# Eight raw and four split expert-weight pieces in place of six and five

**Profile.** How to read it: one execution, slowest core, us unless ns; L and a number is a source line. 1 busy time by engine, 2 the same in 40 slices (tenths; PEclk the granted TensorE clock), 3 DMA queues, 4 the chain that set the end, 5 groups by cost and what they waited for, 6 DMA issues and landing times. The chain is left out here.

```text
span 2633.4 us, 42344 instructions
## 1 busy us (share of the span) xinstructions
PE 2267.8 (86%) x17219; PEld 1955.9 (74%) x17219; DVE 1417.6 (54%) x1995; ACT 1029.8 (39%) x1666; POOL 334.8 (13%) x353
## 2 busy tenths in 40 slices
PE   6997787988899999998994869879599898899992
PEld 4985565778899999998983657779376666687782
DVE  5566556775522222235566665764356565645546
ACT  4232135674422122214331356752344454534433
POOL 0045333001000000000164323010200000000002
PEclk8999798999899999998997998989799999999996
DMA  5332763901222223112305700011557877756653
GB/s 215 98 87 32 208 220 129 333 1 56 73 81 65 72 80 81 56 50 74 89 20 127 211 22 1 1 41 47 210 184 252 272 246 255 270 181 202 207 178 148
DMA packets 370850, 340.78 MB, mean 129 GB/s; under 512 B 90593, under 2 KB 339887, under 8 KB 369647
## 3 DMA queue, kind: packets, MB, share of 16 engines
q1 hardware_dynamic: 354447, 279.26, 34.8%
q10 hardware_dynamic: 11520, 41.95, 4.9%
q0 software_dynamic: 4704, 17.04, 1.6%
HBM read 287.42 MB, written 50.79 MB: 128 GB/s over the span
## 5 line engine op out<-in xcount | busy, mean ns | idle before, releaser
L2799 DVE TENSOR_TENSOR w_lo<-w_raw,w_hi 128x2048 fp32r<-128x2048 f32 (+1 forms) x138 | 306.2, 2229 | 125.0 <-ACT w_hi L2639 124.7
L2639 ACT CAST w_hi<-w_raw 128x2048 fp32r<-128x2048 f32 (+1 forms) x138 | 254.7, 1855 | 8.9 <-PE ps L2571 6.1
L2539 PE MATMUL ps<-w_hi,h_hi 128*128 128x512 f32 (+1 forms) x528 | 205.9, 390 | 32.2 <-DVE w_lo L2799 32.2
L2539 PE MATMUL ps<-w_lo,h_hi 128*128 128x512 f32 (+1 forms) x528 | 200.1, 379 | 0.0
L2539 PE MATMUL ps<-w_hi,h_lo 128*128 128x512 f32 (+1 forms) x528 | 199.8, 378 | 0.0
L3079 PE MATMUL ps<-ffn_h_hi,w_hi_ffn 128*128 128x320 f32 x704 | 161.5, 311 | 5.5 <-DVE ffn_h_lo L379 4.2
L3079 PE MATMUL ps<-ffn_h_lo,w_hi_ffn 128*128 128x320 f32 x704 | 161.2, 310 | 0.0
L3079 PE MATMUL ps<-ffn_h_hi,w_lo_ffn 128*128 128x320 f32 x704 | 161.1, 310 | 0.0
L1850 DVE TENSOR_TENSOR p_lo<-ps,p_hi 128x512 fp32r<-128x512 f32 (+1 forms) x196 | 123.4, 630 | 52.2 <-ACT p_hi L1922 47.9
L2539 PEld LDWEIGHTS ps<-w_hi,h_hi 128*128 128x128 f32 x528 | 101.5, 192 | 63.3 <-issue 26.5
L1922 ACT CAST p_hi<-ps 128x512 fp32r<-128x512 f32 (+1 forms) x196 | 106.3, 543 | 88.6 <-PE ps L1739 88.3
(11 more groups left out here) (488 smaller groups left out, 5445.9 us busy)
## 6 DMA issues: line engine op xcount, KB each, us to landing
w_raw<-in_moe_w_gu SPq DMA_DIRECT2D x186, 512.0 KB, 4.9
w_raw<-in_moe_w_down SPq DMA_DIRECT2D x41, 1024.0 KB, 5.4
G_decay<-in_ada_w ACTq DMA_DIRECT2D x54, 512.0 KB, 4.8
w_ahead<-in_ffn_w_gu SPq DMA_DIRECT2D x44, 512.0 KB, 5.2
slots_h<-tm SPq DMA_DIRECT2D x14, 1024.0 KB, 11.2
slots_y<-tm SPq DMA_DIRECT2D x13, 1024.0 KB, 11.5
w_ahead<-in_ffn_w_down SPq DMA_DIRECT2D x16, 704.0 KB, 4.7
oA<-in_ada_w ACTq DMA_DIRECT2D x20, 512.0 KB, 4.9
```

What stands on the lines that cost most here:

```text
L2539: mm = pe.matmul(ps[:, bank, 0:2 * columns(u)], x[:, k, tile * P:(tile + 1) * P], gate_up(wt, u, k), start=(k == 0 and n == 0), stop=(k == ...
L2639: act.copy(part(whi, n), raw_piece(n)).then_inc(s["w_hi"], 1)
L2799: dve.tensor_tensor(part(wlo, n), raw_piece(n), part(whi, n).bitcast(F32), ALU.subtract).then_inc(s["w_lo"], 1)
```

**Starting point.**

| what | value |
|---|---|
| median of three runs | 2634.58 us |
| profiled execution: time, span | 2635.11 us, 2633.4 us |
| TensorE (PE) busy | 2267.8 us, 86% |
| VectorE (DVE) busy | 1417.6 us, 54% |
| ScalarE (ACT) busy | 1029.8 us, 39% |
| VectorE subtraction into `wlo`, 138 times | 2229 ns each |
| ScalarE rounding into `whi`, 138 times | 1855 ns each |

**Computes.**

```python
def moe_swiglu(h, router, w_gu, w_down):          # h: 640 x 1024 in all
    hf = h.reshape(B * T, D)
    logits = (hf @ router).astype(jnp.float32)
    top_v, top_i = lax.top_k(logits, 2)
    wts = jax.nn.softmax(top_v, axis=-1)
    gate = jnp.sum(jax.nn.one_hot(top_i, 8) * wts[..., None], axis=-2)
    g, u = jnp.split(jnp.einsum('nd,edf->nef', hf, w_gu), 2, axis=-1)   # w_gu: 8 x 1024 x 2816
    act = jax.nn.silu(g) * u * gate[..., None]
    return jnp.einsum('nef,efd->nd', act, w_down)                       # w_down: 8 x 1408 x 1024
...
x = x + g_f * f
```

**Change tried.** Two constants of the slot scheme change; the memory is the same, 16 pieces (6 + 2x5 before, 8 + 2x4 after). All slot numbers, last users and wait counts follow from them by the formulas above.

```diff
         ORDER += [("d", NU - 1, 0)]
         NP = len(ORDER)
-        RAW, HL = 6, 5
+        RAW, HL = 8, 4
         raw_slot = [n % RAW for n in range(NP)]
         incs = [32 if kind == "g" else 16 for kind, _, _ in ORDER]
         landed = [sum(incs[m] for m in range(n + 1) if raw_slot[m] == raw_slot[n]) for n in range(NP)]
```

**Forecast.** TensorE was taken to bound the rounds, with losses at round boundaries: 7 + 24 + 8 + 5 + 3 + 5 = 52 us, less a little for overlap, giving 2682 us, slower, with a range of 2658 to 2706 us.

**After the run.** The edit cost 1.7% of the run time.

The changed kernel takes 2680.3 us (median of four, 2679.68 to 2688.77) beside 2636.94 us for the kernel before in the same comparison: a ratio of 1.0171, 95% interval 1.0147 to 1.0196. It is slower.

A forecast was written before the change was run, and what follows sets the result against it.

The forecast's parts named there:

- the rounds are set by TensorE: Inside the expert rounds: TensorE sets the pace, busy 80.89 of 82 us in a 192-row round, 96.35 of 100 in a 256-row one.
- deeper raw slots have little to give: Within rounds: of TensorE's 32.2 us of waits for split pieces, none is a load that came late.
- four split slots suffice within a round: Within a round: no loss from four split slots, as pieces are split only after the product that frees theirs.
- a 192-row round after another starts 7 us late: Boundary between two 192-row rounds: piece 0 lands some 5.5 us after the last down product; start about 7 us late.
- each 128-row round costs 12 us: The two 128-row rounds: late start for load and splits, plus a stretch with nothing fetched ahead; 12 us each, 24 together.
- a stretch for want of fetched pieces: Within a 128-row round: with nothing fetched ahead, its 17 MB at 293 GB/s lengthen it, as part of the 12 us.
- the 8.5 that the load and the splits were to cost: Start of a 128-row round: load plus 1.90 and 2.29 us of split; begins near 2069.7 instead of 2061.19 us.
- each 128-row round is followed by 4 us: Boundary after each 128-row round: 4 us lost, 8 us in the sum.
- the last two 256-row rounds start 2.5 us late each: Boundaries before the last two 256-row rounds: 2.5 us lost at each, 5 us in the sum.
- the two additional first loads cost 3 us: Start of the expert stage: extra initial loads beside the token scatter cost 3 us.
- the end costs 5 us: End of the stage: eight fetched pieces and a later split delay the last store, 5 us.
- the predicted sum: Whole change: 7 + 24 + 8 + 5 + 3 + 5 = 52 us, less a little where waits overlap.

**Why the prediction was right.**

The expert stage works in rounds of 192, 192, 128, 192, 128 and three times 256 rows, and each round brings its weights as numbered pieces through raw slots, where they land, and split slots, where their high and low parts stand. The main cause is one shared raw slot. A round has 17 pieces, and 17 leaves 1 when divided by 8, so the last piece of a round and the first of the next share raw slot 0. SyncE loads in order, so the next round's first piece, and the seven behind it, wait until the last piece has been split, and in 192-row rounds multiplied. Putting that sharing alone into the old kernel, with six raw and five split slots, lengthened the expert stage by 779.0 - 747.7 = 31.3 us and the kernel to 2667.71 us. The second cause is the same accident among the split slots, as 17 also leaves 1 when divided by 4: with the raw sharing removed and the split sharing left, the kernel took 2664.62 us and the rounds were 19.1 us longer than before. With both removed, but still eight raw and four split slots, they took 685.0 us against 684.9, and the kernel 2640.4 us against 2634.84. The two overlap: together they cost the rounds 42.8 us, not 31.1 (the raw sharing alone) + 19.1 = 50.2.

The prediction was 2682 us, and 2680.3 was measured. Point by point:

- That the rounds are set by TensorE and deeper raw slots have little to give: right. Eight raw and four split slots without shared ones left TensorE's waits for split pieces at 31.3 us, before 32.2.
- That four split slots suffice within a round: right. The rounds of the kernel without shared slots are as long as before.
- That a 192-row round after another starts 7 us late, for the load: the wait was 6.16 us.
- That each 128-row round costs 12 us, by the load, the two split steps and a stretch for want of fetched pieces: half right. The wait grew by 10.1 - 1.88 = 8.2 us, near the 8.5 that the load and the splits were to cost. The stretch did not come: from its first multiplication on, the first such round took 66.6 us, before 66.8. Its loads ran at a DMA share of 0.79, before 0.88.
- That each 128-row round is followed by 4 us: too much; the waits there grew by 2.1 and 2.6 us.
- That the last two 256-row rounds start 2.5 us late each: the waits grew from 2.16 to 4.31 us.
- What the sum did not have: a slower TensorE. In the rounds TensorE was busy 646.9 us against 637.9 for the same products; 2.9 of these 9.0 us fall in the second 192-row round and 4.0 in the last two 256-row rounds. After the 4.31 us wait at 2411.8 us the granted clock was 0.68 for the next 8.2 us, where it was 1.00 before the change. That is a mixture of the two levels, 1.2 and 2.4 GHz, and single products took 0.63 instead of 0.39 us. The Trainium skill, "TensorE: Matmul & The Clock Gate", Part 1, says that the array falls to half its clock when idle. The trace agrees for this wait, and for the one of 4.31 us at 2515.5 us: there two products still took 0.50 and 0.48 us, the next ones 0.63, and the granted clock was 0.57 over 3.5 us. After shorter waits it went either way: 1.00 behind 2.16 us before the change, and 0.79 behind 2.15 us with eight raw and four split slots and none shared. The 9.0 us made up for the stretch that did not come.
- That the two additional first loads cost 3 us beside the token scatter, which writes the sorted tokens at the stage's start: the head, from the first scaled tokens to the first multiplication, grew by 6.2 us, and by another way, told in the last section.
- That the end costs 5 us, as fetched pieces and a later split delay the last store: 6.3 us, and only the split delays the store. It was issued 8.4 us after the last product, before 6.25, since two splits and not one now stand ahead of it; with the split slot of the last piece moved alone it was 6.24 again. From the store to the next stage's gather it took 13.2 us, before 9.1, with the fetched pieces still landing: 203 GB/s moved in that stretch, before 117. With its raw slot moved alone it was 9.2 us.

So the mechanism was right, but that the total came so close was luck: the stretch and the waits after 128-row rounds were sized too large, the clock was left out, and the head was too small. In the profiled executions the expert stage lost 53.2 us, and the predicted sum was 52. The whole kernel lost 44.6 us there, as the identical parts ahead of and behind the stage happened to be 8.6 us shorter.

The order of the loads is what turned one late slot into eight late pieces. SyncE waited up to 42.3 us for one slot, and then issued the eight DMAs of the first four pieces in one run and the other four pieces right behind them. The Trainium skill, "DMA: Bandwidth & Descriptors", section "Anatomy of one DMA — SWDGE (gpsimd) path", says that DMA engines do not wait on semaphores; the issuing sequencer does, before dispatch. The section is on GpSimd's DMAs; the trace agrees for SyncE's.

**What to carry to other kernels.**

When slot numbers restart in each round, look at the last users across the boundary, not only at the number of slots: the pieces of a round modulo the slots tell whether the next first piece waits for this round's last. An in-order issuer passes such a wait on to all loads behind it. A slot for the last piece that the next round needs late takes the wait away at no cost in memory.

**What the runs showed of the hardware that was not expected.**

The head of the stage, ahead of its first multiplication, grew by 6.2 us, and the likely reason is a small load that stands behind large ones. The timeline of SyncE's queue, after the change, at the stage's start, and TensorE's wait for what it brings:

```profile
1858.65 19.04 SPq L2412 DMA_DIRECT2D w_raw<-in_moe_w_gu  x4
1877.73 1.22 SPq L2407 DMA_DIRECT2D w_raw<-in_moe_w_down  x1
1880.43 0.34 SPq L2415 DMA_DIRECT2D tokens_then_blocks<-slots_h  x1
```

```profile
1891.59 1.12 PE L2509 MATMUL ps<-cst,tokens_then_blocks 128*128 128x128 f32 x4 [6.67 <-DMA tokens_then_blocks<-slots_h]
```

From the first of these loads to the end of the token scatter, scatter and loads together moved 366 GB/s, as before the change, and the scatter ended as early: after 24.8 us, before 24.3. But the token block (the load from `slots_h`) was issued right behind piece 7, and its first product started 11.2 us after that issue; before it was 5.9 us (1886.72 to 1892.65). The wait was 6.67 us instead of 1.21, and the products behind it ran slow (1.12 us for four, before 0.66). The wait was 5.4 to 6.9 us in the four kernels with eight raw slots, whether they share a slot or not, and 1.21 and 0.9 us in the two with six. No run changed the place of this load alone, so the reason is read from the timeline and not shown.

Executions of identical code ahead of the stage differed by up to 14.6 us between the profiled kernels. Differences below that are read here from the stage, and not from medians. TensorE's clock differed as well: behind waits of 2.16 and 2.15 us it was 1.00 in the kernel before and 0.79 in the one with eight raw and four split slots and none shared.
